# A chunked RWKV-7 mixer: score products on 64 rows and columns in place of 128

**Trace summary.** The page is one execution under the profiler, slowest core; times in us unless marked ns, Lnnn a source line. Parts: engine busy times, 40 slices in busy tenths (PEclk is TensorE's granted clock), DMA queues, the critical chain, the costliest instruction groups (busy, mean ns, idle before and its releaser), DMA issues.

```text
span 2400.1 us, 31669 instructions
## 1 busy us (share of the span) xinstructions
PE 1882.4 (78%) x12027; PEld 1644.1 (69%) x12027; DVE 1386.1 (58%) x3586; ACT 1037.1 (43%) x1378; POOL 1289.3 (54%) x1216
## 2 busy tenths in 40 slices
PE   6999976666669559996877489888799588679766
PEld 3676765555558449886877378877699576479655
DVE  1032455666775586765464976855533889823662
ACT  2212145445454544445454444444422655521645
POOL 2000267777766365555554555645543777823774
PEclk9999985565669769898989689889765788765757
DMA  9677789999999787789999777879987999986897
GB/s 377 259 288 275 261 326 376 356 379 387 401 334 392 239 298 246 276 285 387 415 359 342 257 259 260 305 279 392 416 306 221 348 347 391 360 323 216 329 375 269
DMA packets 278674, 774.75 MB, mean 323 GB/s; under 512 B 44408, under 2 KB 55936, under 8 KB 278524
## 3 DMA queue, kind: packets, MB, share of 16 engines
q0 software_dynamic: 165888, 604.05, 68.1%
q1 hardware_dynamic: 100260, 162.67, 18.7%
q10 hardware_dynamic: 12376, 6.01, 0.9%
HBM read 769.01 MB, written 3.65 MB: 322 GB/s over the span
## 4 chain that ended last, share of the span: by engine, by line
PE 48%; DVE 17%; POOL 11%; DMA 11%; ACT 6%; issue 6%; SPq 1%; DVEq 0%; ACTq 0%; POOLq 0%
PE ps L858 12%; PE ps L1176 11%; POOL ARENA L2244 11%; PE ps L756 8%; DVE ARENA L1745 5%; DMA ARENA<-in_peer_v,CURV 4%; PE ps L954 4%; ACT ARENA L1561 3%; DMA ARENA<-in_rwkv_g 2%; DMA ARENA<-in_peer_u,CURU 2%; PE ps L731 1%; DMA ARENA<-in_rwkv_wo 1%; PE ps L937 1%; DMA ARENA<-in_w_ada 1%; SPq L640 1%
## 5 line engine op out<-in xcount | busy, mean ns | idle before, releaser
L1176 PE MATMUL ps<-ident,ARENA 128*128 128x128 f32 x4608 | 819.2, 339 | 319.6 <-ACT ARENA L1561 319.0
L2244 POOL DMA_INDIRECT ARENA<-in_peer_v,CURV x576 | 651.8, 1132 | 639.0 <-PE ps L1176 521.3
L1176 PEld LDWEIGHTS ps<-ident,ARENA 128*128 128x128 f32 x4608 | 687.4, 178 | 423.3 <-ACT ARENA L1561 398.5
L1745 DVE SCALAR_TENSOR_TENSOR ARENA<-ARENA 128x1024 f32<-128x1024 f32 x576 | 699.4, 1223 | 362.9 <-DMA ARENA<-in_peer_u,CURU 346.4
L2244 POOL DMA_INDIRECT ARENA<-in_peer_u,CURU x576 | 621.4, 1079 | 444.6 <-DVE ARENA L1726 244.5
L1561 ACT ACTIVATE ARENA<-ARENA,CF 128x1024 f32<-128x1024 f32 x576 | 646.0, 1142 | 386.8 <-DMA ARENA<-in_peer_v,CURV 372.3
L858 PE MATMUL ps<-ARENA 128*128 128x128 f32 (+1 forms) x2304 | 347.3, 316 | 37.3 <-issue 15.2
L858 PEld LDWEIGHTS ps<-ARENA 128*128 128x128 f32 x2304 | 341.9, 238 | 40.5 <-issue 15.8
L1204 ACT ACTIVATE ARENA<-ps 128x512 f32<-128x512 f32 (+6 forms) x219 | 117.8, 551 | 511.7 <-PE ps L858 127.3
L756 PE MATMUL ps<-ARENA 128*128 128x288 f32 x768 | 192.3, 412 | 0.0
L756 PEld LDWEIGHTS ps<-ARENA 128*128 128x128 f32 x768 | 147.1, 193 | 40.4 <-issue 0.3
(11 more groups left out here) (311 smaller groups left out, 1710.1 us busy)
## 6 DMA issues: line engine op xcount, KB each, us to landing
ARENA<-in_w_ada SPq DMA_DIRECT2D x24, 2048.0 KB, 11.1
ARENA<-in_peer_wq SPq DMA_DIRECT2D x16, 2048.0 KB, 18.9
ARENA<-in_conv_w_in SPq DMA_DIRECT2D x6, 2048.0 KB, 14.3
ARENA<-in_rwkv_wr SPq DMA_DIRECT2D x6, 2048.0 KB, 23.2
ARENA<-in_rwkv_wk SPq DMA_DIRECT2D x6, 2048.0 KB, 20.0
ARENA<-in_rwkv_wv SPq DMA_DIRECT2D x6, 2048.0 KB, 21.4
ARENA<-in_rwkv_wo SPq DMA_DIRECT2D x6, 2048.0 KB, 19.4
ARENA<-in_peer_u,CURU POOLq DMA_INDIRECT x576, 6.2
```

The source lines that it names most:

```text
L1176: m = pe.matmul(ps[:, acc + c // 4, c % 4 * P:(c % 4 + 1) * P], rows[:, c * P:(c + 1) * P], ident[:], start=(first and k == 0 and c % 4 == ...
L1745: v.scalar_tensor_tensor(rows, rows, 1.0, HTOK[:, u % UNITS // 8, :], ALU.mult, ALU.mult, accum_out=ZB[:, u % 2, k:k + 1]).then_inc(s_z, 1)
L2244: pool.indirect_dma_start(rows, None, tab, bass.IndirectOffsetOnAxis(ap=idx[:, k:k + 1], axis=0)).then_inc(landed, 16)
```

**Old kernel.**

- time, median of 3: 2408.91 us (2394.46 to 2409.47)
- profiled execution, time: 2402.08 us
- profiled execution, span: 2400.1 us
- PE (matmul) busy: 1882.4 us, 78%
- PEld (weight load) busy: 1644.1 us, 69%
- DVE busy: 1386.1 us, 58%
- POOL busy: 1289.3 us, 54%
- ACT busy: 1037.1 us, 43%
- DMA: 774.75 MB, mean 323 GB/s
- mean granted TensorE clock: 0.786 of full speed
- chain that ended last: PE 48%, DVE 17%, POOL 11%, DMA 11%, ACT 6%, issue 6%

**Task.**

```python
def wkv_scan(r, w, k, v, a, b, s0):
    """RWKV-7 per-token recurrence. All (B,T,H,N) float32; s0 (B,H,N,N) indexed [value i, key j]."""
    def step(S, inp):
        rt, wt, kt, vt, at, bt = inp
        sa = jnp.einsum('bhij,bhj->bhi', S, at)
        S = S * wt[:, :, None, :] + sa[..., None] * bt[:, :, None, :] + vt[..., None] * kt[:, :, None, :]
        return S, jnp.einsum('bhij,bhj->bhi', S, rt)
...
    y, S = wkv_scan(r_h, decay, k_h, v_h, -kk, kk * a_h, s0.astype(jnp.float32))
```

**Patch.** The score products of chunk `ch` take only its 64 rows of the right operand, its 64 x 64 block of the score matrix, and write its 64 rows of PSUM. The state products with AF and RF write 64 rows too; they keep their 128 contracted rows. The two copies into RH and SA move the chunk's 64 rows.

```diff
@@ TensorE
-                                pe.matmul(o[:, c % 4 * P:(c % 4 + 1) * P], b.AF[:, c, :], state_of(ch, c), start=True, stop=False,
+                                pe.matmul(o[rows, c % 4 * P:(c % 4 + 1) * P], b.AF[:, c, rows], state_of(ch, c), start=True, stop=False,
...
-                                    m = pe.matmul(o[:, h % 8 * HS:h % 8 * HS + HS], GG[:, 0, half_slot(h, q), :], b.VT[:, h * HS:(h + 1) * HS],
+                                    m = pe.matmul(o[rows, h % 8 * HS:h % 8 * HS + HS], GG[rows, 0, half_slot(h, q), rows], b.VT[rows, h * HS:(h + 1) * HS],
...
-                                m = pe.matmul(o[:, j * HS:(j + 1) * HS], GG[:, 3, half_slot(h, q), :],
-                                              b.RH[:, j // 2, HS * (j % 2):HS * (j % 2) + HS], start=True, stop=True)
+                                m = pe.matmul(o[rows, j * HS:(j + 1) * HS], GG[rows, 3, half_slot(h, q), rows],
+                                              b.RH[rows, j // 2, HS * (j % 2):HS * (j % 2) + HS], start=True, stop=True)
...
-                                pe.matmul(o[:, c % 4 * P:(c % 4 + 1) * P], b.RF[:, c, :], state_of(ch, c), start=True, stop=False,
+                                pe.matmul(o[rows, c % 4 * P:(c % 4 + 1) * P], b.RF[:, c, rows], state_of(ch, c), start=True, stop=False,
...
-                                    oh = o[:, h % 8 * HS:h % 8 * HS + HS]
-                                    pe.matmul(oh, GG[:, 1, half_slot(h, q), :], b.SA[:, c % 4, HS * hp:HS * hp + HS], start=False, stop=False,
+                                    oh = o[rows, h % 8 * HS:h % 8 * HS + HS]
+                                    pe.matmul(oh, GG[rows, 1, half_slot(h, q), rows], b.SA[rows, c % 4, HS * hp:HS * hp + HS], start=False, stop=False,
...
-                                    m = pe.matmul(oh, GG[:, 2, half_slot(h, q), :], b.VT[:, h * HS:(h + 1) * HS], start=False, stop=True,
+                                    m = pe.matmul(oh, GG[rows, 2, half_slot(h, q), rows], b.VT[rows, h * HS:(h + 1) * HS], start=False, stop=True,
@@ ScalarE
-                            copy(f"sq{q}_{4 * ch}.{g}", 0, b.RH, four)
+                            copy(f"sq{q}_{4 * ch}.{g}", 0, b.RH[rows], lambda o: four(o[rows]))
...
-                            copy(f"sq{q}_{4 * ch + 1}.{g}", 0, b.SA, four)
+                            copy(f"sq{q}_{4 * ch + 1}.{g}", 0, b.SA[rows], lambda o: four(o[rows]))
```

**Outcome.** The edit cost 1.4% of the run time.

| | before | changed |
|---|---|---|
| time, median of 23 | 2412.06 us | 2445.97 us |
| ratio, 95% interval | | 1.014 (1.0103 to 1.0177) |
| profiled execution, time | 2402.08 us | 2442.53 us |
| profiled execution, span | 2400.1 us | 2440.4 us |
| PE busy | 1882.4 us | 1936.0 us |

The ratio compares undisturbed runs only; the medians are over all runs. VectorE, ScalarE (1037.4 us) and the bytes moved did as much as before. TensorE did less arithmetic and was busy for 54 us longer.

The account below looks back on a forecast made before the run. The prediction took TensorE to set the pace in the prompt tiles' chunk chain, at a granted clock of 0.93. Saving 29 us on score instructions and adding 24 us for alternation took 2409 to 2404 us, range 2388 to 2427 us.

Parts of the forecast that it names:

- TensorE sets the pace there, so what it gains or loses reaches the end: Two prompt tiles' chunk chain, about 947 to 1600 us: TensorE busy 91.24 of 100 us; its changes reach the end, less gathers.
- The time of a score instruction falls from 0.112 to 0.056 us, 29 us in all: Eight pieces of 64 score instructions: 64 weight columns halve each one's time, removing 3.6 us a piece, 29 us in all.
- Alternation of 128-row and 64-row products costs 0.38 us a block, 24 us: Right-hand sides and output rows: mixing row counts adds 0.38 us per column block, eight blocks a piece, eight pieces, 24 us.
- The sum is 5 us less work, 2404 us: Whole chunk-chain path: 29 us saved less 24 us added gives 5 us less, so 2409 becomes 2404 us.
- The strongest way to slower: Score instructions stay near 0.112 us while alternation costs its full 24 us: 2433 us; slower by over 1% had chance 0.13.

**Why the prediction was wrong.**

The main cause: TensorE's granted clock fell from full (2.4 GHz) to half (1.2 GHz) beside the changed stages, above all for 54.6 us in each of the two prompt tiles, and TensorE is what all else waits for there. In the first of those stretches it was busy for 54.36 us. Two runs show it. With full-size products added whose results are thrown away, some 21.6 us of extra TensorE work, the granted clock beside these stages was 0.92 to 0.93 again and the kernel took 2417.4 us in place of 2446. With every product of the change kept, but the 128-row state products first and the 64-row score products after them in each stage, both long falls were gone and the kernel took 2385.5 us, 1.3% faster than before the change (ratio 0.9872, 0.979 to 0.9953). One shorter fall, of most of 19 us in the last of the chunk passes, was left in it.

The numbers below are those of the eight pieces (two tiles, two halves of the heads, two chunks), which lie in four stretches of the trace, 387.9 us long before the change. A block is the work of one of the four pairs of heads in a stage.

**"TensorE sets the pace there, so what it gains or loses reaches the end": right.** The four stretches grew by 45.2 us with VectorE and GpSimd doing the same work, and the whole program by 1.4%.

**"The time of a score instruction falls from 0.112 to 0.056 us, 29 us in all": nearly right, and for a narrower reason.** The 0.112 is the time from one start to the next; it doesn't follow from the 1.97 us that the prediction divides by 16 (that is 0.123), but from the 1.81 us to the next instruction's start. The solve's 16 instructions fell from these 1.81 us to 1.04 us, 0.065 us each. With 64 weight columns and all 128 rows all stages together saved 27 us by their timelines, 3 of them in the state products, whose columns the change narrows too and which the prediction left out; the stretches lost 23.0 us. With 64 rows and all 128 columns nothing got cheaper: the solve took 3.64 us at half clock, nearly twice its 1.97 us at full clock before. The Trainium skill (TensorE: Matmul & The Clock Gate, "LDWEIGHTS (loading the stationary operand)") says that a weight load takes time by its columns, and the rows don't matter; both runs agree.

**"Alternation of 128-row and 64-row products costs 0.38 us a block, 24 us": somewhat too high.** The figure was carried over from the state update, whose weights are 128 columns wide. With 64 columns everywhere a block of right-hand sides took 0.45 us with uniform rows and 0.74 us alternating, a block of output rows 0.69 and 0.97: 0.29 and 0.28 us, 18 us in 64 blocks. With 128 columns alternation cost 0.33 us a block. The sum of all direct prices at full clock is then a gain of 27 - 18 = 9 us; the run with added work gives 7.6 us by subtraction. The prediction had 5. The Trainium skill (TensorEngine Tiling (Array Packing), "Key Properties") says that a change of tiling mode drains the engine; the trace agrees that each change costs time, 1.7 us a piece less when the products were grouped, and doesn't show the drain itself.

**"The sum is 5 us less work, 2404 us": the step that failed.** It added durations read at a granted clock of 0.93 and took that clock as given. The clock depends on what the engine is given to do. By subtraction the changed kernel would have been 7.6 us faster in the four stretches if its clock had held; the fall cost 53 us, and the net was 45.2 us slower. The strongest way to slower that was named, a time per instruction that doesn't fall, was not what happened either. The Trainium skill (TensorE: Matmul & The Clock Gate, "What's actually happening") says that a gate passes all or half of TensorE's clock pulses by how busy the engine has been. The two levels agree with the rows: the granted clock was 0.50 throughout both long falls and full in the 7.3 us before the first. The busy share of a profile doesn't tell which it will be: the engine counted as busy 54.36 of 54.60 us and stayed at half clock.

**Which part of the change did it.** With the right-hand sides alone changed the kernel took 2431.4 us (ratio 1.0106, 1.0034 to 1.0178), with a fall of 20.5 us in one of the four stretches and shorter ones elsewhere, so this stage starts a fall, and more than this stage is needed for the long ones. With the solve alone on 64 rows, beside 64 columns everywhere, the clock held (2383.8 us). Alternation by itself is not enough: the run with added work alternated in the same two stages and kept its clock.

**What stays open.** That grouping removes the long falls is measured; whether it is the pauses at each change of shape, or how the small products and the pauses add up with the 0.88 us wait before the solve, is not told apart. Nor is it shown why the clock, once down, stayed there for 54.6 us while TensorE had work all the time. The rows show only where it rose, in both tiles: behind the last changed stage and 16 products of one shape, within 24 transposes that ran without a break. And none of the runs says why the grouped version still lost its clock in the last piece.

**What to carry to other kernels.**

Don't add up TensorE durations across a change that makes its products smaller or mixes array shapes: read the granted clock of the stretch, and treat it as part of the answer, since a fall to half costs the whole stretch and not only the changed products. Narrow the weight columns, which is where the time was in this kernel, and leave the contracted rows at 128 when zeros are there anyway; that took 0.8% off. If shapes must be mixed, run all products of one shape and then all of the other; here the order alone was worth about 60 us.

**What the runs showed that was not expected.**

- The granted clock went to 0.50 and stayed there for 54.6 us with TensorE busy 54.36 us, at the same place in both tiles, after an idle time of no more than 0.88 us. The kernel before has the same idle time at the same place, at full clock.
- Adding 21.6 us of discarded matmul work brought the changed kernel's ratio to the kernel before from 1.014 down to 1.0003.
- A product with 64 contracted rows and 128 weight columns is no cheaper than one with 128 rows, and placed beside 128-row products it was the worst version of all: 2515.12 us, 4.4% over before.
- Alternation cost nearly the same at either width, 0.33 us a block with 128 weight columns and 0.29 us with 64. A comparison of before and after shows only 0.07 us in the right-hand sides, because the narrower columns hide the rest: the price of a change of shape has to be read against a version that is alike in all but that.
